# A swapped copy of q stored beside k and q, and the context's k loaded pair by pair

## The chip, the core and the metric

The kernel runs on one core of one Trainium2 chip. The core has TensorE (PE, with its weight loads as PEld), VectorE (DVE), ScalarE (ACT), GpSimd (POOL) and SyncE (SP), and 16 DMA engines that carry the transfers which SP and ACT issue. The metric is the device time of one execution in microseconds (us), lower is better.

## The reference

Two layers over 1024 latent tokens (a grid of 16 rows by 64 columns) with 256 context tokens, width 1024, all in f32. Layer 0 is gated grouped-query attention; layer 1, the one that the change touches, is gated neighbourhood attention with 16 heads of 64: each latent token attends to a window of 8 rows by 16 columns and to all 256 context tokens.

```
q, k, v, g = split(h @ w_in)                       # for latent and for context tokens
s_loc = q . k_window * scale + rpb[head, row offset, column offset]
s_ctx = q . k_ctx * scale
p     = softmax(concat(s_loc, s_ctx))
o     = p_loc @ v_window + p_ctx @ v_ctx
x     = x + gate * ((o * silu(g)) @ w_out)
return rms_norm(x, final_g)
```

## The kernel before, in words

The program has five blocks, one after the other; the change touches the last two.

**Precision.** A matmul operand in f32 is carried as two parts, a high one (rounded to the matmul's type) and a low one (the rest). A projection is three matmuls: high by high, low by high, high by low (L1483 to L1485). A head has only 64 dimensions, so the scores do it in two matmuls over all 128 rows: a stored row block has the high part of k or q in rows 0 to 63 and the low part in rows 64 to 127. `q1 . k` gives high by high plus low by low; with the halves of q exchanged (`q2`), `q2 . k` gives the two mixed products (L1878, L1879).

**Projections (`out_and_second_projections`).** 24 column tiles of 128 columns are computed: n = 0 to 7 are q (head pairs), 8 to 15 k, 16 to 23 the gate; v follows. A q tile is 2 chunks of 24 matmuls over 512 tokens, a k tile has a third chunk for the context's 256 tokens. Before tile n starts, PE waits for the weights of tile n, split into parts (`w2l`), and for the eviction of tile n-2 (`evicted`). The weights of two tiles come as one load of 1 MB (`weights`, L1342). ACT splits the high part of the weights of tile n (L1569) and after that evicts tile n-2 (`out`, L1579 for q, L1587 and L1590 for k); for n = 8 and 10 it splits v weights between the two (L1604). DVE does the low parts in the same order. So eviction of tile n-2 stands behind the weights of tile n on ACT and on DVE.

SP's queue holds, in the order of the code: for even n, the weights of the next pair of tiles; then the stores of tile n; after tiles 2 and 3 also a 1 MB load of v weights (L1352). A tile of q is evicted into one of three stage slots (`p_stage`, high half and low half of the slot), and `store` writes it to DRAM with four transfers of 256 KB: high or low part, head a of the pair. A transfer takes 64 rows of the stage, for all four column strips, in pieces of 1 KB. A slot is used again once `stored[slot]` has counted its transfers.

The DRAM layout of k and q is `kq_scratch[pair, strip, 128 rows, 1536 columns]`: 2 x 512 columns of k, 2 x 256 of q, so 6 KB a row. The context's k is `k_ctx_scratch[16 heads, 128, 256]`.

**Attention (`neighbourhood_and_out`).** 32 units u: 4 strips of 16 columns by 8 head pairs. A unit has four steps p (two heads by two halves of the rows). In a step PE computes 128 x 640 scores (`scores`), DVE adds the bias and takes the maximum (L2017), ACT exponentiates (L1950), PE transposes (`turn`, L1890), ACT and DVE evict in two parts, PE multiplies by v (`product`). From step 36 on, so from unit 9, PE also does the output projection of the strip before (`out_project`); every fourth unit ends a tile of 128 tokens, whose norm is taken by ACT and DVE, stored (L1984) and whose successor's x is loaded (L1980), 512 KB each, by ACT's queue.

SP's queue, unit by unit: `kq_in` (the 768 KB of k and q, then two transfers of 128 KB that bring the same q's rows 64 to 127 into rows 0 to 63 of `q_swapped` and the other way round), `bias_in` twice (384 KB each), `vg_in` (four transfers of v of 128 KB with 32 rows each, v of the context 256 KB, gate 128 KB). In front of unit 0 stands one load of the context's k for all heads, 2 MB in pieces of 1 KB (L1856). `vg_in(u)` waits until unit u-2 has been multiplied by v, and `kq_in(u+1)` stands behind it. There are two slots for k and q and for v, three for the bias.

Of the kernel before, what the change touches and what calls it, by code (L numbers as in the profile page):

```python
# [17 lines left out]
F32 = mybir.dt.float32  # L18
F32R = mybir.dt.float32r
# [1174 lines left out]
def out_and_second_projections(c, io, consts, mod, qk, hi, lo, wa, w1, w_out, w, w_out1):  # L1194
# [35 lines left out]
    with c.scope():  # L1230
# [59 lines left out]
        def stored_by(i):  # L1290

            return sum(16 if o >= item(2 * KT) else 64 for o in range(i % 3, i, 3))

# [22 lines left out]
        with c.block() as block:  # L1316
            @block.sync
            def _(sp):
# [36 lines left out]
                def store(n, j=0):  # L1355
# [9 lines left out]
                    for low in range(2):  # L1365
                        for a in range(2):
                            from_ = stage[64 * a:64 * a + 64, slot, low * NLAT:low * NLAT + width].bitcast(F32)
                            if KT <= n and j == 0:
                                to = io["kc"][2 * (n - KT) + a, 64 * low:64 * low + 64, :]
                            else:  # L1370
                                at = 2 * STRIP_KEYS + 256 * a if n < KT else STRIP_KEYS * a + 256 * (j - 1)
                                to = io["kq"][n % KT, :, 64 * low:64 * low + 64, at:at + 256].rearrange("s p n -> p s n")
                                from_ = from_.rearrange("p (s n) -> p s n", s=STRIPS)
                            sp.dma_start(to, from_).then_inc(stored[slot], 16)

                def v_store(u):
# [372 lines left out]
def neighbourhood_and_out(c, io, consts, w_hi, w_lo):  # L1749
# [3 lines left out]
    with c.scope((0, 139.5)):  # L1753
        kc = c.sb("k_ctx", [P, NH, NCTX], F32R)
        kq, vs = c.sb("kq_strip", [P, 2, 2 * STRIP_KEYS + 512], F32R), c.sb("v_strip", [P, 2, 6, 256], F32R)
        qx = c.sb("q_swapped", [P, 2, 512], F32R)
        g = c.sb("gate_in1", [P, 3, 256])
# [8 lines left out]
    with c.scope():  # L1766
        S, TB = c.ps("nS", [P, 2, 512]), c.ps("nTB", [P, 2, 512])
        O, acc = c.ps("nO", [P, 2, 512]), c.ps("nacc", [P, 2, 512])
        kcl, gl, zero = c.sem("k_ctx_in"), c.sem("gain_in"), c.sem("bias_zeroed")
        qkl, vl = [c.sem(f"qk_in{i}") for i in range(2)], [c.sem(f"v_in{i}") for i in range(2)]  # L1770
# [51 lines left out]
        with c.block() as block:  # L1822
            @block.sync
            def _(sp):
# [8 lines left out]
                def kq_in(u):  # L1833
# [3 lines left out]
                    sp.dma_start(kq[:, slot, :].bitcast(F32), io["kq"][i, s]).then_inc(qkl[slot], 16)  # L1837
                    for b in range(2):
                        sp.dma_start(qx[64 * b:64 * b + 64, slot, :].bitcast(F32),
                                     io["kq"][i, s, 64 * (1 - b):64 * (1 - b) + 64, 2 * STRIP_KEYS:]).then_inc(qkl[slot], 16)  # L1840

# [12 lines left out]
                for u in range(UNITS):  # L1854
                    if u == 0:
                        sp.dma_start(kc[:, :, :].bitcast(F32), io["kc"].rearrange("h p n -> p h n")).then_inc(kcl, 16)  # L1856
                    kq_in(u)
# [7 lines left out]
            def _(pe):  # L1865
                def scores(p):
                    s, i, a, f, slot = place(p)
                    if p == 0:
                        pe.wait_ge(kcl, 16)
                    if p % 4 == 0:  # L1870
                        pe.wait_ge(qkl[slot], 48 * (p // 8 + 1))
                    if p:
                        pe.wait_ge(mxd, p)
                    at = 256 * a + f * P
                    q1, q2 = kq[:, slot, 2 * STRIP_KEYS + at:2 * STRIP_KEYS + at + P], qx[:, slot, at:at + P]
                    for at, loc, ctx, n in pieces(f):
# [222 lines left out]
def backbone(nc, io, stop=None):  # L2099
    with ExitStack() as stack:  # L2100
# [13 lines left out]
        io["gd"] = scratch("gate_scratch", [KT, P, T])  # L2114
        io["kq"] = scratch("kq_scratch", [PAIRS, STRIPS, P, 2 * STRIP_KEYS + 2 * 256])
        io["kc"] = scratch("k_ctx_scratch", [NH, P, NCTX])
        io["vd"] = scratch("v_scratch", [PAIRS, 4, GRID_W, 4, 4 * ND])
# [68 lines left out]
```

## Time and profile before

| | us |
|---|---|
| median of 3 runs | 1786.4 (1784.12 to 1795.12) |
| the profiled execution | 1790.98 |
| its span | 1788.9 |
| TensorE busy | 1622.4 (91% of the span) |
| VectorE, ScalarE, GpSimd busy | 799.0, 782.9, 310.7 |
| mean granted TensorE clock | 0.958 of full speed |

Stages of the span: up to about 895 us layer 0 and its output projection; 880 to 968 us the q tiles of layer 1, 968 to 1109 the k tiles, 1109 to 1176 the gate tiles, then v until 1293; from 1297 the attention of layer 1 (strip 0 until 1404, units 8 to 31 until 1742) and the last tiles until 1789. The page of the profile also gives the span in 40 slices: TensorE is at nine tenths or more in nearly all slices up to 1290 us and lower in the last quarter, where the DMA engines are the busiest (150 to 260 GB/s).

### The profile page before, as it was taken

The numbers are of one execution on the slowest core, as the hardware profiler recorded it, in microseconds if no ns is written. First come the engines' busy times: TensorE is split into PE (matmuls) and PEld (weight loads), VectorE is DVE, ScalarE is ACT, GpSimd is POOL, SyncE is SP. The second block draws the span as 40 slices with busy tenths as digits, with TensorE's granted clock in tenths as the row PEclk, the third lists the DMA queues.
The fourth block names the chain that finished last, engine by engine and source line by source line (L and its number), as shares of the span: only waits on it lengthen the run. The fifth ranks groups of instructions, "written<-read, shape, count | busy, mean of one in ns | idle before, by whom it ended". The sixth has DMA issues, their size and how long they took to land. (4 is left out here: it accounts for less than half of the span.)

```text
span 1788.9 us, 26339 instructions
## 1 busy us (share of the span) xinstructions
PE 1622.4 (91%) x9936; PEld 1398.4 (78%) x9936; DVE 799.0 (45%) x1866; ACT 782.9 (44%) x1802; POOL 310.7 (17%) x331
## 2 busy tenths in 40 slices
PE   7799999998999999899999998999958998779876
PEld 3177778897899999788788886899847887778764
DVE  1612211216888888644323322102136675556551
ACT  4211222216777777655512212112136775567551
POOL 0202110001222111100200000046003332223220
PEclk9899999999999999999999999999969998899888
DMA  7456411317111540142155576253399877787852
GB/s 279 145 165 187 122 45 51 123 64 228 29 21 22 157 157 16 55 127 82 59 175 155 176 210 197 101 171 93 92 256 256 238 239 209 197 224 201 220 127 59
DMA packets 188177, 256.17 MB, mean 143 GB/s; under 512 B 33954, under 2 KB 144116, under 8 KB 188020
## 3 DMA queue, kind: packets, MB, share of 16 engines
q1 hardware_dynamic: 185876, 246.10, 46.8%
q10 hardware_dynamic: 2176, 8.39, 2.0%
q8 instruction: 80, 1.31, 0.3%
q14 instruction: 45, 0.37, 0.1%
HBM read 193.62 MB, written 76.66 MB: 151 GB/s over the span
## 5 line engine op out<-in xcount | busy, mean ns | idle before, releaser
L2017 DVE CUSTOM_DVE_ANT_0 nprob<-nS,bias_sets 128x640 f32<-128x640 f32 x128 | 105.4, 823 | 171.4 <-PE nS L1879 85.7
L1483 PE MATMUL p<-h_hi,w_hi 128*128 128x512 f32 (+1 forms) x448 | 169.4, 378 | 10.2 <-ACT g_stage L1597 4.2
L1484 PE MATMUL p<-h_lo,w_hi 128*128 128x512 f32 (+1 forms) x448 | 168.8, 377 | 0.0
L1485 PE MATMUL p<-h_hi,w_lo 128*128 128x512 f32 (+1 forms) x448 | 168.5, 376 | 0.0
L600 PE MATMUL pp<-h_hi,w_hi 128*128 128x512 f32 (+1 forms) x432 | 157.1, 364 | 8.6 <-PEq L124 8.6
L1959 ACT CAST npt_hi<-nTB 128x256 fp32r<-128x256 f32 (+1 forms) x256 | 100.1, 426 | 144.5 <-PE nTB L1890 143.6
L601 PE MATMUL pp<-h_lo,w_hi 128*128 128x512 f32 (+1 forms) x432 | 154.0, 356 | 0.0
L602 PE MATMUL pp<-h_hi,w_lo 128*128 128x512 f32 (+1 forms) x432 | 154.0, 356 | 0.0
L1109 ACT ACTIVATE prob<-S,nm,qk_inv 128x512 f32<-128x512 f32 (+1 forms) x208 | 146.3, 706 | 8.3 <-DVE nm L1045 8.3
L1063 DVE TENSOR_TENSOR ptlo<-TB,pthi 128x512 fp32r<-128x512 f32 (+1 forms) x192 | 114.7, 598 | 29.7 <-ACT pthi L1121 27.9
L1121 ACT CAST pthi<-TB 128x512 fp32r<-128x512 f32 (+1 forms) x192 | 99.2, 517 | 63.1 <-PE TB L990 62.7
L1878 PE MATMUL nS<-k_ctx,kq_strip 128*128 128x128 f32 (+1 forms) x192 | 51.5, 284 | 81.0 <-DMA q_swapped<-kq_scratch 77.3
L1038 DVE TENSOR_REDUCE mx<-S 128x1 f32<-128x512 f32 (+1 forms) x208 | 116.8, 580 | 16.0 <-PE S L982 14.6
L2030 DVE TENSOR_TENSOR npt_lo<-nTB,npt_hi 128x256 fp32r<-128x256 f32 (+1 forms) x256 | 114.7, 483 | 18.7 <-ACT npt_hi L1959 17.4
L1950 ACT ACTIVATE nprob<-nprob,nnm 128x640 f32<-128x640 f32 x128 | 107.0, 836 | 26.9 <-DVE nnm L2017 26.0
L990 PE MATMUL TB<-ident,prob 128*128 128x128 f32 x672 | 108.7, 275 | 1.8 <-ACT prob L1109 0.9
L600 PEld LDWEIGHTS pp<-h_hi,w_hi 128*128 128x128 f32 x432 | 82.6, 191 | 32.8 <-issue 22.1
L1878 PEld LDWEIGHTS nS<-k_ctx,kq_strip 128*128 128x128 f32 x192 | 38.7, 202 | 88.4 <-DMA q_swapped<-kq_scratch 58.3
L1890 PE MATMUL nTB<-ident,nprob 128*128 128x128 f32 x640 | 100.8, 291 | 7.6 <-DVE npt_lo L2030 6.7
L1915 PE MATMUL nO<-npt_hi,v_strip 128*128 128x256 f32 (+1 forms) x384 | 107.1, 308 | 0.0
L1483 PEld LDWEIGHTS p<-h_hi,w_hi 128*128 128x128 f32 x448 | 84.9, 190 | 27.5 <-issue 9.6
L667 ACT CAST w_hi<-w_raw 128x1024 fp32r<-128x1024 f32 x16 | 16.8, 1048 | 202.9 <-PE pp L602 179.2
(228 smaller groups left out, 4306.6 us busy)
## 6 DMA issues: line engine op xcount, KB each, us to landing
kq_scratch<-p_stage SPq DMA_DIRECT2D x96, 256.0 KB, 4.0
kq_strip<-kq_scratch SPq DMA_DIRECT2D x32, 768.0 KB, 6.4
bias_sets<-bias_scratch SPq DMA_DIRECT2D x64, 384.0 KB, 8.3
v_strip<-v_scratch SPq DMA_DIRECT2D x128, 128.0 KB, 3.1
wmod<-in_mod_w SPq DMA_DIRECT2D x24, 512.0 KB, 4.5
wside<-in_mod_w SPq DMA_DIRECT2D x12, 1024.0 KB, 5.0
bias_scratch<-bias_wide_scratch SPq DMA_DIRECT2D x16, 768.0 KB, 10.9
w_raw<-in_na_w_in SPq DMA_DIRECT2D x11, 1024.0 KB, 7.7
```

Source lines behind the costliest of these rows:

```text
L600: pe.matmul(acc, whi[:, k, ws], hi[:, k, a:a + width], start=(k == 0), stop=False)
L601: pe.matmul(acc, whi[:, k, ws], lo[:, k, a:a + width], start=False, stop=False)
L602: last = pe.matmul(acc, wlo[:, k, ws], hi[:, k, a:a + width], start=False, stop=(k == KT - 1))
L990: last = pe.transpose(TB[:, no % 2, b * P:(b + 1) * P], prob[:, p % 5, a + b * P:a + (b + 1) * P], consts["ident"][:, :])
L1038: dve.tensor_reduce(mx[:, p % 5, k:k + 1], S[:, score_bank(p, k), 0:n], AX, ALU.max).then_inc(mxd, 1)
L1063: dve.tensor_tensor(lo[:, blocks, :], TB[:, no % 2, 0:n].rearrange("p (b q) -> p b q", q=P), hi[:, blocks, :], ALU.subtract).then_inc(lod, 1)
L1109: act.activation(prob[:, p % 5, a:a + n], S[:, score_bank(p, k), 0:n], ACT.Exp, bias=nm[:, p % 5:p % 5 + 1], scale=q_scale(h - 1, p) if p ...
L1483: pe.matmul(ps[:, bank, 0:width], whi[:, k, ws], hi[:, k, a:a + width], start=(k == 0), stop=False)
L1484: pe.matmul(ps[:, bank, 0:width], whi[:, k, ws], lo[:, k, a:a + width], start=False, stop=False)
L1485: last = pe.matmul(ps[:, bank, 0:width], wlo[:, k, ws], hi[:, k, a:a + width], start=False, stop=(k == KT - 1))
L1915: pe.matmul(to[:, at:at + width], stat, hi[:, 256 * j + at:256 * j + at + width], start=first, stop=False)
L2030: dve.tensor_tensor(ptlo[:, p // 2 % 2, to, :], TB[:, k, 0:n * P].rearrange("p (b q) -> p b q", q=P), pthi[:, p // 2 % 2, to, :], ALU.subt ...
```

## The change

The scratch row of k and q grows from 1536 to 2048 columns (6 to 8 KB). `store` of a q tile writes every piece twice: to its own half of the rows and, 512 columns further on, to the other half. The semaphore counts of the stage slots follow (128 for a q tile in place of 64; `item(KT)` is the first item of the k tiles). In the attention `q_swapped` is gone: one transfer of 1 MB (128 rows of 8 KB) brings k, q and swapped q of a unit, and PE waits for 16 counts instead of 48. The context's k is laid out by pair, and each of the first eight units loads its own pair, 256 KB in pieces of 2 KB, with a semaphore for each pair. Bytes loaded by the attention are the same as before; bytes stored by the projections are 8 MB more.

```
 def stored_by(i):
-    return sum(16 if o >= item(2 * KT) else 64 for o in range(i % 3, i, 3))
+    return sum(128 if o < item(KT) else 64 if o < item(2 * KT) else 16 for o in range(i % 3, i, 3))
 # store(n, j), for low in range(2), for a in range(2):
-    to = io["kc"][2 * (n - KT) + a, 64 * low:64 * low + 64, :]
+    to = io["kc"][n - KT, 64 * low:64 * low + 64, a, :]
 ...
     sp.dma_start(to, from_).then_inc(stored[slot], 16)
+    if n < KT:
+        to = io["kq"][n, :, 64 * (1 - low):64 * (1 - low) + 64, at + 512:at + 768].rearrange("s p n -> p s n")
+        sp.dma_start(to, from_).then_inc(stored[slot], 16)
 # neighbourhood_and_out
-    kq = c.sb("kq_strip", [P, 2, 2 * STRIP_KEYS + 512], F32R)
-    qx = c.sb("q_swapped", [P, 2, 512], F32R)
+    kq = c.sb("kq_strip", [P, 2, 2 * STRIP_KEYS + 1024], F32R)
-    kcl = c.sem("k_ctx_in")
+    kcl = [c.sem(f"k_ctx_in{i}") for i in range(PAIRS)]
 # kq_in
     sp.dma_start(kq[:, slot, :].bitcast(F32), io["kq"][i, s]).then_inc(qkl[slot], 16)
-    for b in range(2):
-        sp.dma_start(qx[64 * b:64 * b + 64, slot, :].bitcast(F32),
-                     io["kq"][i, s, 64 * (1 - b):64 * (1 - b) + 64, 2 * STRIP_KEYS:]).then_inc(qkl[slot], 16)
 # SP's loop over units
-    if u == 0:
-        sp.dma_start(kc[:, :, :].bitcast(F32), io["kc"].rearrange("h p n -> p h n")).then_inc(kcl, 16)
+    if u < PAIRS:
+        sp.dma_start(kc[:, 2 * u:2 * u + 2, :].bitcast(F32), io["kc"][u]).then_inc(kcl[u], 16)
 # scores
-    if p == 0:
-        pe.wait_ge(kcl, 16)
+    if p % 4 == 0 and s == 0:
+        pe.wait_ge(kcl[i], 16)
-        pe.wait_ge(qkl[slot], 48 * (p // 8 + 1))
+        pe.wait_ge(qkl[slot], 16 * (p // 8 + 1))
-    q1, q2 = kq[:, slot, 2 * STRIP_KEYS + at:2 * STRIP_KEYS + at + P], qx[:, slot, at:at + P]
+    q1, q2 = kq[:, slot, at:at + P], kq[:, slot, at + 512:at + 512 + P]   # at now has the 2 * STRIP_KEYS
```

SP's queue before, from the weights of tiles 2 and 3 to those of tiles 6 and 7 (L1342 a pair's weights, L1352 v weights, L1374 stores; x8 is two q tiles of four):

```order
L1342 DMA w_raw<-in_na_w_in 128x8x256
L1374 DMA kq_scratch<-p_stage 64x4x256 x8
L1342 DMA w_raw<-in_na_w_in 128x8x256
L1374 DMA kq_scratch<-p_stage 64x4x256 x4
L1352 DMA wv_raw_8826<-in_na_w_in 128x8x256
L1374 DMA kq_scratch<-p_stage 64x4x256 x4
L1352 DMA wv_raw_8829<-in_na_w_in 128x8x256
L1342 DMA w_raw<-in_na_w_in 128x8x256
```

The same queue now, of which this is the middle: the weights of tiles 4 and 5, the stores of tile 2, and the first v weights (L1377 is the store to the other half):

```order
L1342 DMA w_raw<-in_na_w_in 128x8x256
L1374 DMA kq_scratch<-p_stage 64x4x256
L1377 DMA kq_scratch<-p_stage 64x4x256
L1374 DMA kq_scratch<-p_stage 64x4x256
L1377 DMA kq_scratch<-p_stage 64x4x256
L1374 DMA kq_scratch<-p_stage 64x4x256
L1377 DMA kq_scratch<-p_stage 64x4x256
L1374 DMA kq_scratch<-p_stage 64x4x256
L1377 DMA kq_scratch<-p_stage 64x4x256
L1352 DMA wv_raw_8826<-in_na_w_in 128x8x256
```

Eight stores of 256 KB now stand where four stood, for each of the eight q tiles; between the weights of tiles 4, 5 and those of tiles 6, 7 there are 16 instead of 8. Everything after the q tiles stands in the order in which it stood.

SP's queue at the start of the attention before, units 0 and 1 (context's k, k and q, swapped q, bias, v, v of the context, gate):

```order
L1856 DMA k_ctx<-k_ctx_scratch 128x16x256
L1837 DMA kq_strip<-kq_scratch 128x1536
L1839 DMA q_swapped<-kq_scratch 64x512 x2
L1830 DMA bias_sets<-bias_scratch 128x768 x2
L1847 DMA v_strip<-v_scratch 32x1024 x4
L1849 DMA v_strip<-v_ctx_scratch 128x512
L1852 DMA gate_in_13363<-gate_scratch 128x256
L1837 DMA kq_strip<-kq_scratch 128x1536
```

And now:

```order
L1855 DMA k_ctx<-k_ctx_scratch 128x512
L1839 DMA kq_strip<-kq_scratch 128x2048
L1832 DMA bias_sets<-bias_scratch 128x768 x2
L1846 DMA v_strip<-v_scratch 32x1024 x4
L1848 DMA v_strip<-v_ctx_scratch 128x512
L1851 DMA gate_in_13394<-gate_scratch 128x256
L1855 DMA k_ctx<-k_ctx_scratch 128x512
L1839 DMA kq_strip<-kq_scratch 128x2048
```

In front of unit 0's k and q stand 256 KB instead of 2 MB; the other 1.75 MB stand in front of the k and q of units 1 to 7. A unit has one transfer for k and q instead of three.

## Rows read from the trace of the kernel before

**Rows 1.** Page, part 4: the chain that ended last, by line.
```profile
DMA q_swapped<-kq_scratch 7%; PE nTB L1890 3%; PE nS L1879 2%; PE nS L1878 2%; PE nO L1916 2%; PE nO L1915 2%; DMA x_strip<-x_scratch 1%; PE nacc L1927 1%; SPq L1849 1%; PE nacc L1929 1%; PE nacc L1928 1%; SPq L1847 1%; PE nO L1905 1%; ACT x_work L1974 0%; ACT L1976 0%
```
**Rows 2.** Waits: who, for whom: us in total, times, longest.
```profile
ACT w_hi L1569 <- DMA w_raw<-in_na_w_in: 118.2, 9, 15.1
...
PE nS L1878 <- DMA q_swapped<-kq_scratch: 77.3, 12, 22.1
...
DVE nprob L2017 <- DMA bias_sets<-bias_scratch: 69.2, 14, 10.3
```
**Rows 3.** Windows: length, busy of PE, PEld, DVE, ACT, POOL, clock, DMA share, GB/s.
```profile
921.67:941.72 20.05, 20.05 (x90) 16.63 (x89) 2.81 (x9) 2.03 (x3) 0.00 (x0) 1.00 0.85 262
945.66:961.08 15.42, 15.42 (x69) 12.78 (x68) 2.81 (x9) 2.03 (x3) 0.00 (x0) 1.00 0.69 205
...
1108.00:1112.00 4.00, 3.31 (x8) 2.67 (x9) 1.23 (x1) 2.46 (x5) 0.00 (x0) 0.50 0.64 183
...
1297.00:1404.00 107.00, 73.04 (x538) 69.69 (x538) 58.40 (x168) 60.67 (x151) 26.85 (x42) 0.84 0.98 254
1404.00:1742.00 338.00, 286.72 (x2022) 268.39 (x2023) 199.59 (x553) 209.82 (x509) 98.36 (x145) 0.91 0.76 206
```
**Rows 4.** Timeline of SP's queue in the q tiles: start, us, line, transfers issued.
```profile
921.67 2.93 SPq L1374 DMA_DIRECT2D kq_scratch<-p_stage  x4
...
933.35 0.89 SPq L1342 DMA_DIRECT2D w_raw<-in_na_w_in  x1
945.66 7.55 SPq L1374 DMA_DIRECT2D kq_scratch<-p_stage  x8
...
967.90 6.96 SPq L1374 DMA_DIRECT2D kq_scratch<-p_stage  x8
```
**Rows 5.** Timeline of ACT there; in brackets its idle time before and who ended it.
```profile
917.75 1.05 ACT L1569 CAST w_hi<-w_raw 128x1024 fp32r<-128x1024 f32 x1 [12.86 <-DMA w_raw<-in_na_w_in]
...
941.74 1.05 ACT L1569 CAST w_hi<-w_raw 128x1024 fp32r<-128x1024 f32 x1 [15.09 <-DMA w_raw<-in_na_w_in]
...
946.38 1.05 ACT L1569 CAST w_hi<-w_raw 128x1024 fp32r<-128x1024 f32 x1 [2.60 <-PE p L1485]
...
961.10 1.05 ACT L1569 CAST w_hi<-w_raw 128x1024 fp32r<-128x1024 f32 x1 [12.69 <-DMA w_raw<-in_na_w_in]
...
968.14 1.05 ACT L1569 CAST w_hi<-w_raw 128x1024 fp32r<-128x1024 f32 x1 [3.20 <-PE p L1485]
...
982.09 1.05 ACT L1569 CAST w_hi<-w_raw 128x1024 fp32r<-128x1024 f32 x1 [11.92 <-DMA w_raw<-in_na_w_in]
```
**Rows 6.** Timeline of DVE at tile 10 and of PE at tile 18.
```profile
987.52 2.73 DVE L1696 TENSOR_TENSOR p_stage<-p,p_stage 128x256 fp32r<-128x256 f32 x8
...
1108.69 0.76 PE L1483 MATMUL p<-h_hi,w_hi 128*128 128x512 f32 x1 [4.20 <-ACT g_stage L1597]
```
**Rows 7.** The chain in order of time, strip 0: start, us, what.
```profile
1301.50 13.05 DMA q_swapped<-kq_scratch
...
1404.17 0.58 PE nS L1878
```
**Rows 8.** The same chain, first and last of the five long q_swapped pieces after it.
```profile
1479.33 13.82 DMA q_swapped<-kq_scratch
...
1711.54 14.33 DMA q_swapped<-kq_scratch
```
**Rows 9.** Timeline of DVE at the first of these five.
```profile
1494.87 0.82 DVE L2017 CUSTOM_DVE_ANT_0 nprob<-nS,bias_sets 128x640 f32<-128x640 f32 x1 [9.83 <-DMA bias_sets<-bias_scratch]
```
**Rows 10.** DMA issues, unit 17 (gate at 1508.79, k and q 1509.26): count, KB, landing.
```profile
kq_strip<-kq_scratch SPq DMA_DIRECT2D x1, 768.0 KB, 5.3
bias_sets<-bias_scratch SPq DMA_DIRECT2D x2, 384.0 KB, 7.3
q_swapped<-kq_scratch SPq DMA_DIRECT2D x2, 128.0 KB, 6.6
gate_in<-gate_scratch SPq DMA_DIRECT2D x1, 128.0 KB, 2.7
```

More of the change, by code:

```diff
@@ L1754, in neighbourhood_and_out @@
         kc = c.sb("k_ctx", [P, NH, NCTX], F32R)
-        kq, vs = c.sb("kq_strip", [P, 2, 2 * STRIP_KEYS + 512], F32R), c.sb("v_strip", [P, 2, 6, 256], F32R)
-        qx = c.sb("q_swapped", [P, 2, 512], F32R)
+        kq, vs = c.sb("kq_strip", [P, 2, 2 * STRIP_KEYS + 1024], F32R), c.sb("v_strip", [P, 2, 6, 256], F32R)
         g = c.sb("gate_in1", [P, 3, 256])
@@ L1768, in neighbourhood_and_out @@
         O, acc = c.ps("nO", [P, 2, 512]), c.ps("nacc", [P, 2, 512])
-        kcl, gl, zero = c.sem("k_ctx_in"), c.sem("gain_in"), c.sem("bias_zeroed")
+        kcl, gl, zero = [c.sem(f"k_ctx_in{i}") for i in range(PAIRS)], c.sem("gain_in"), c.sem("bias_zeroed")
         qkl, vl = [c.sem(f"qk_in{i}") for i in range(2)], [c.sem(f"v_in{i}") for i in range(2)]
@@ L1867, in scores @@
                     s, i, a, f, slot = place(p)
-                    if p == 0:
-                        pe.wait_ge(kcl, 16)
+                    if p % 4 == 0 and s == 0:
+                        pe.wait_ge(kcl[i], 16)
                     if p % 4 == 0:
-                        pe.wait_ge(qkl[slot], 48 * (p // 8 + 1))
+                        pe.wait_ge(qkl[slot], 16 * (p // 8 + 1))
                     if p:
                         pe.wait_ge(mxd, p)
-                    at = 256 * a + f * P
-                    q1, q2 = kq[:, slot, 2 * STRIP_KEYS + at:2 * STRIP_KEYS + at + P], qx[:, slot, at:at + P]
+                    at = 2 * STRIP_KEYS + 256 * a + f * P
+                    q1, q2 = kq[:, slot, at:at + P], kq[:, slot, at + 512:at + 512 + P]
                     for at, loc, ctx, n in pieces(f):
@@ L2114, in backbone @@
         io["gd"] = scratch("gate_scratch", [KT, P, T])
-        io["kq"] = scratch("kq_scratch", [PAIRS, STRIPS, P, 2 * STRIP_KEYS + 2 * 256])
-        io["kc"] = scratch("k_ctx_scratch", [NH, P, NCTX])
+        io["kq"] = scratch("kq_scratch", [PAIRS, STRIPS, P, 2 * STRIP_KEYS + 4 * 256])
+        io["kc"] = scratch("k_ctx_scratch", [PAIRS, P, 2, NCTX])
         io["vd"] = scratch("v_scratch", [PAIRS, 4, GRID_W, 4, 4 * ND])
```

## The prediction, made before the changed kernel ran

> **What bounds the kernel now.** I read the page's chain first. Its largest single entry is the transfer of `q_swapped` [rows 1], so the change aims at something that does set time. The table of waits says who pays: PE before the scores 77.3 us, and beside it DVE 69.2 us for the bias [rows 2]. The two belong together, since the bias stands behind swapped q in the same queue. The windows then separate two regimes. In strip 0 (1297 to 1404) the DMA engines are busy 0.98 of the time at 254 GB/s and PE 73 of 107 us; later their share is 0.76 and PE works 287 of 338 us [rows 3]. So strip 0 is bound by the transfers; after it PE's own work is the bound, apart from five places where the chain rests 13.8 to 14.3 us on one swapped q [rows 8].
>
> The reader should look as closely at the place where the new stores go. There PE is busy all the time (20.05 of 20.05 us at clock 1.00, [rows 3]), so anything late shows in full. Is something nearly late? Yes: ACT waits 118.2 us for weights [rows 2], and its split of them comes just before PE needs them. For tile 6 the weights end ACT's wait at 941.74; the eviction of tile 4 follows behind them and ends when SP starts its store, 945.66; PE is through with tile 5 just before 946.38, where ACT was released by it [rows 4, 5]. The margin is about 0.5 us. For tile 8: 961.10, 967.90, and PE through at 968.1 [rows 4, 5]: 0.2 us. For tile 4: 917.75 and 921.67, against 946.4 - 21.8 = 924.6 (two q tiles are 968.14 - 946.38 = 21.8): 2.9 us.
>
> **The change, part by part.**
>
> *a) The added stores: 32 issues of 256 KB, 1 MB more per q tile, all in front of weights in the same queue.* Four issues take SP 2.93 us [rows 4], so eight take 5.9. What a megabyte costs the DMA engines: from store 2 to the landing of tile 6's weights they moved 20.05 us x 262 GB/s = 5.25 MB in 0.85 x 20.05 = 17.0 busy us [rows 3], so 3.4 us per stored MB (1.05 MB) at full share and 4.0 at the observed pace. I take 3.7. Lower bound 2.9, SP's issue alone; upper bound 4.5, a lower pace with 16 stores in a row.
>
> - Tile 4 has one more MB in front: weights at 917.8 + 3.7 = 921.5, eviction of tile 2 3.9 us later, 925.4. PE wants 924.6. Late by 0.8.
> - Tile 6: from the start of store 2 to the weights took 20.1 us; two more MB make it 27.5: 925.4 + 27.5 = 952.9, eviction of tile 4 at 956.8. PE wants 925.4 + 21.8 = 947.2. Late by 9.6.
> - Tile 8: from store 4 to the weights took 15.4 us with the engines busy 0.69 of it, 10.6 us [rows 3]. With 7.2 more they are busy 17.8, at a share of 0.9 in 19.7 us. The eviction of tile 6 comes 6.8 later: 26.5 against 21.8. Late by 4.7.
> - Tile 10: 982.09 - 967.90 = 14.2 becomes about 19.7; then to the end of DVE's eviction (987.52 + 2.73 = 990.25, 8.2 later) [rows 5, 6]: 27.9, against two k tiles at 5/4 of a q tile's columns, about 27.4. Late by 0.5, and hidden behind the next term.
> - After an idle time PE is slow. Behind a gap of 4.2 us [rows 6] the granted clock was 0.50, so 1.2 GHz instead of 2.4, and the 3.31 busy us of that window did half their work [rows 3]. I take 2.2 us per restart. The one of tile 6 lies inside the wait of tile 8, the one of tile 8 counts.
> - k tiles: the same queue is tight there too, and starts later against PE. 1 us.
>
> Sum 0.8 + 9.6 + 4.7 + 2.2 + 1.0 = 18.3 us. With the lower price (2.9) tile 4 is covered and it is about 11; with the upper, 25.
>
> *b) The merged transfer, strip 0.* In unit 17 the 768 KB of k and q land at 1509.3 + 5.3 = 1514.6, the gate before them at 1508.8 + 2.7 = 1511.5, so they took 3 us; the two swapped parts, issued around 1510, land at 1516.6 in the mean, 2 us behind, and the last nearly 3 [rows 10]. That is 256 KB in a time in which the strip's rows move 768. At the strip's rate they need 1.0 us. As landings 1 to 1.9 us are saved; the engines, which already work on the bias meanwhile, are relieved of less. I take 0.8 per unit, 6.4 over eight units. Bounds 0 (the same bytes) and 1.9.
>
> The Trainium skill (SBUF — State Buffer, "Door 1: The DMA port swizzle") says a transfer of 64 rows reaches only 8 of 16 ports, and the advice there is one transfer of 128 rows. Rows 10 agree in direction. By the rule 256 KB would go at half the rate and the merging be worth 1.0 us in landing, not 1.9.
>
> *c) The context's k.* Unit 0 waits until 1314.6 [rows 7] behind 2 MB. With 0.25 MB in front it may start some 7 us earlier. But in strip 0 the queue is the bound, and units 1 to 7 then carry 0.25 MB each: at 254 GB/s [rows 3] 1 us per unit, 7 us by unit 8. It is given back. I leave 0.6 for longer pieces. Strip 0 together: 7 us, bounds 2 and 13.
>
> *d) The merged transfer at the five tile ends.* Swapped q lands at 1479.33 + 13.82 = 1493.15 [rows 8], and DVE starts at 1494.87, released by the bias [rows 9]. So the bias, which comes at most 1.7 us after q, is the next thing late: what q gains beyond that counts only if the bias gains too. The bytes in front of the bias stay. I take 1.2 us for each, 6 us, bounds 0.5 and 2.5 each (2.5 and 12). That SP issues two transfers less is hidden, since the transfers queue for 14 us.
>
> *e) Free.* The other units: PE's work covers their transfers, landed 7.3 us after issue with the bias [rows 10] while a unit takes 338 / 24 = 14 us [rows 3]. If that cover went, each would cost what strip 0's do. Scores read the same tiles from other columns: same matmuls.
>
> **Sum.** 18.3 - 7 - 6 = +5.3 us. The profiled execution took 1790.98 (span 1788.9 and 2.1 around it), so 1796.3. It was 4.6 above the median of the runs; against the median 1786.4 it is **1792**.
>
> **The rivals.**
>
> 1. *The stores are hidden.* For it: over whole q tiles the DMA share is 0.69 to 0.85, not 1. It needs 2 MB more to cost less than the margin of 0.5 us at tile 6, or the weights to overtake the stores. Against it: SP issues in order, and its own time (2.9 us per tile) is already more than that. Half hidden: 5 to 8 us lost, 13 won, 1780; wholly: 1773.
> 2. *Slower: the bytes decide in the attention.* The bias is behind the same bytes as before, and only its landing matters: then strip 0 gives 2 us and the five places 0.5 each, 4.5 in all. It decides where the engines work on the bias during the swapped q anyway, which its landing only 0.7 us after the mean of q's [rows 10] speaks for. 18.3 - 4.5: 1800; with the upper price of the stores 1807.
> 3. *Slower: 8 KB rows.* Rows of q and k now lie 8 KB apart, strips of a pair 1 MB, both powers of two. If the 1 KB pieces then went a quarter slower, each stored MB would cost 0.9 us more, 10 us in the q tiles and about as much in the k tiles, whose queue has no reserve: 1812. The DMA: Bandwidth & Descriptors page of the Trainium skill, "Latency and other measured facts", tells of such losses from a pitch of 512 KB up. Against it stands that weights at a pitch of 16 KB come at a normal rate within the 262 GB/s of rows 3. No run here shows the 1 MB pitch.
> 4. *Faster: the whole queue loosens.* If transfers of 64 rows slow their neighbours as well, strip 0 could lose 2 us per unit (from (1404.2 - 1314.6) / 8 = 11.2 [rows 7] to PE's busy 73 / 8 = 9.1 [rows 3]) and the tile ends 3 each: 16 + 15 won. With half of a) lost, 1786 - 22: 1764.
>
> **How the numbers follow.** My forecast (the q tiles stall at 6 and 8, the attention gains 8 to 20): 0.50, with its own range 1781 to 1803. Rival 1: 0.15, 1770 to 1782. Rival 2: 0.20, 1798 to 1808. Rival 3: 0.05. Rival 4: 0.10, 1755 to 1770. A measurement of this kernel tells about 1% from no change, so below 1768.5 is faster and above 1804.3 slower. Faster: nine tenths of rival 4 and a little of rival 1: 0.11. Slower: 0.4 of rival 2, rival 3, a tenth of mine: 0.17. Same: 0.72. The range leaves out rival 4, rival 3 and the ends of rival 2: 1774 to 1806.
>
> **What would show it.** In the q tiles PE would have gaps in front of tiles 6 and 8, of 8 to 11 and 3 to 6 us, released by DVE's low part of the eviction, and ACT's waits for weights would grow by some 25 us; if PE shows no gap before 1000 us, a) is wrong. The attention, from its first transfer to unit 8, would take about 100 us instead of 107, with unit 0 starting 7 us earlier. At the tile ends the chain would rest 12 to 13 us on the strip of k and q, or on the bias, at the same five places. If the chain leaves them, d) is too small; if they stay 14 us long, rival 2 is right. What would overturn the forecast most easily is the price of a stored MB, which enters five times.

## The result and the profile after

| | us |
|---|---|
| before, median of 13 runs | 1786.2 (1778.6 to 1795.1) |
| after, median of 13 runs | 1799.6 (1795.9 to 1807.1) |
| ratio | 1.0079, 95% interval 1.0061 to 1.0098 |
| span of the profiled executions | before 1788.9, after 1797.6 |

By the ratio the kernel is 14 us slower, 0.8% (13.4 us by the medians): inside the range and within the 1% that I had called no change, but on the slower side of the forecast. The starts of PE's tiles and units show where the time went. The table is worked out from the first matmul of each q, k and gate tile and of each unit.

| us | before | after | difference |
|---|---|---|---|
| q tiles (0 to 7) | 88.2 | 108.2 | +20.0 |
| tiles 8 to 17 | 140.7 | 148.4 | +7.7 |
| gate tiles from 18, v | 183.3 | 182.7 | -0.6 |
| last v to unit 0 | 22.7 | 16.7 | -6.0 |
| units 0 to 8 | 100.8 | 92.0 | -8.8 |
| units 9 to 30 | 310.4 | 303.7 | -6.7 |
| rest | 63.0 | 62.1 | -0.9 |

Up to tile 0 both run the same code, and the profiled execution of after needed 3.8 us more for it. The attention scatters too: four executions of other kernels that load it as before (`stores_only`, `stores_half`, `rows_8kb`, `before_weights_early`) had 402 to 408 us from unit 0 to unit 31, the one tabled has 411. So the size of the gain is better taken from the medians of the experiments.

Waits of PE in the new kernel, 895 to 1150 us: who waited for whom, us in total, times, longest.

```profile
PE p L1486 <- DVE p_stage L1690: 11.4, 2, 9.5
PE p L1486 <- DVE p_stage L1699: 8.7, 5, 3.1
PE p L1486 <- issue: 5.4, 1, 5.4
PE p L1486 <- ACT g_stage L1600: 3.4, 1, 3.4
```

28.9 us of idle PE, where the kernel before has 7.7 us there and nothing in the q tiles. The timeline of PE shows the two large ones, in front of tiles 6 and 8 (start, length, line; in brackets the idle time before and who ended it). I had foretold 8 to 11 and 3 to 6 us:

```profile
961.77 0.76 PE L1486 MATMUL p<-h_hi,w_hi 128*128 128x512 f32 x1 [9.50 <-DVE p_stage L1690]
...
991.86 0.55 PE L1486 MATMUL p<-h_hi,w_hi 128*128 128x256 f32 x1 [5.38 <-issue]
```

The second has no releaser by the profile, but it starts 0.09 us after DVE ends the eviction of tile 6 (990.10 + 1.67 = 991.77). The matmul at 961.77 takes 0.76 us, those before it 0.39. The timeline of ACT shows what is late in both cases, the weights of tiles 4, 6, 8 and 10 (compare [rows 5]):

```profile
926.19 1.05 ACT L1572 CAST w_hi<-w_raw 128x1024 fp32r<-128x1024 f32 x1 [17.48 <-DMA w_raw<-in_na_w_in]
...
957.74 1.04 ACT L1572 CAST w_hi<-w_raw 128x1024 fp32r<-128x1024 f32 x1 [27.27 <-DMA w_raw<-in_na_w_in]
...
985.01 1.05 ACT L1572 CAST w_hi<-w_raw 128x1024 fp32r<-128x1024 f32 x1 [23.32 <-DMA w_raw<-in_na_w_in]
...
1015.71 1.05 ACT L1572 CAST w_hi<-w_raw 128x1024 fp32r<-128x1024 f32 x1 [24.95 <-DMA w_raw<-in_na_w_in]
```

SP's queue between the evictions of tile 4 and of tile 6 (16 stores and then the weights of tiles 8 and 9; nine lines of 16 left out):

```profile
961.65 0.59 SPq L1374 DMA_DIRECT2D kq_scratch<-p_stage  x1
962.28 0.62 SPq L1377 DMA_DIRECT2D kq_scratch<-p_stage  x1
962.94 0.63 SPq L1374 DMA_DIRECT2D kq_scratch<-p_stage  x1
963.61 1.19 SPq L1377 DMA_DIRECT2D kq_scratch<-p_stage  x1
964.84 1.14 SPq L1374 DMA_DIRECT2D kq_scratch<-p_stage  x1
966.02 1.07 SPq L1377 DMA_DIRECT2D kq_scratch<-p_stage  x1
...
976.19 0.95 SPq L1377 DMA_DIRECT2D kq_scratch<-p_stage  x1
977.19 1.33 SPq L1342 DMA_DIRECT2D w_raw<-in_na_w_in  x1
```

The first three issues take 0.6 us, the rest 1.04 on average: (977.19 - 961.65) / 16 = 0.97 us per store over all. The windows from the first store of a pair to the arrival of the next weights (columns as in [rows 3]), and the two parts of the attention:

```profile
961.65:984.98 23.33, 23.21 (x91) 18.93 (x92) 2.69 (x9) 0.03 (x1) 0.00 (x0) 0.88 0.80 225
991.79:1015.68 23.89, 23.82 (x122) 20.96 (x123) 2.69 (x9) 0.00 (x0) 0.00 (x0) 0.94 0.78 220
1327.70:1421.70 94.00, 71.36 (x538) 68.07 (x538) 57.65 (x166) 60.01 (x150) 26.11 (x41) 0.86 0.96 286
1421.70:1750.00 328.30, 280.79 (x2018) 262.86 (x2019) 199.74 (x554) 209.99 (x511) 98.32 (x145) 0.93 0.73 213
```

From the first transfer to unit 8 the attention now takes 94 us at 286 GB/s, before 107 us at 254; the units from 8 to 31 take 328 us with a DMA share of 0.73, before 338 with 0.76 [rows 3]. Waits of PE from 1300 to 1800, against 77.3 us on `q_swapped` [rows 2], and the chain's pieces at the five tile ends, against [rows 8]:

```profile
PE nS L1877 <- DMA kq_strip<-kq_scratch: 54.0, 7, 16.2
```

```profile
1494.76 13.55 DMA kq_strip<-kq_scratch
1550.95 14.15 DMA kq_strip<-kq_scratch
1606.70 14.21 DMA kq_strip<-kq_scratch
1664.33 14.10 DMA kq_strip<-kq_scratch
1721.46 13.96 DMA kq_strip<-kq_scratch
```

### The profile page after: what moved, and what is told of

It reads as the page before. It is cut to its first block and busy times, and to the rows that moved or that the text cites. A ratio compares the mean times of both kernels' runs of the same rounds, so it can differ in the third digit from the quotient of the medians.

```text
span 1797.6 us, 26314 instructions
## 1 busy us (share of the span) xinstructions
PE 1623.1 (90%) x9936; PEld 1396.4 (78%) x9936; DVE 799.8 (44%) x1866; ACT 782.8 (44%) x1802; POOL 309.0 (17%) x331
## 3 DMA queue, kind: packets, MB, share of 16 engines
q10 hardware_dynamic: 2176, 8.39, 1.9%
## 5 line engine op out<-in xcount | busy, mean ns | idle before, releaser
L1121 ACT CAST pthi<-TB 128x512 fp32r<-128x512 f32 (+1 forms) x192 | 99.2, 517 | 63.1 <-PE TB L990 62.5
L1038 DVE TENSOR_REDUCE mx<-S 128x1 f32<-128x512 f32 (+1 forms) x208 | 116.7, 580 | 16.7 <-PE S L982 15.4
L2029 DVE TENSOR_TENSOR npt_lo<-nTB,npt_hi 128x256 fp32r<-128x256 f32 (+1 forms) x256 | 114.6, 483 | 18.0 <-ACT npt_hi L1958 16.8
L1674 DVE TENSOR_TENSOR w_lo<-w_raw,w_hi 128x1024 fp32r<-128x1024 f32 x22 | 26.9, 1223 | 190.6 <-ACT w_hi L1572 190.6
L1572 ACT CAST w_hi<-w_raw 128x1024 fp32r<-128x1024 f32 x22 | 23.0, 1048 | 197.0 <-DMA w_raw<-in_na_w_in 156.8
L667 ACT CAST w_hi<-w_raw 128x1024 fp32r<-128x1024 f32 x16 | 16.8, 1048 | 203.9 <-PE pp L602 180.0
```

The source lines that it names most:

```text
L1038: dve.tensor_reduce(mx[:, p % 5, k:k + 1], S[:, score_bank(p, k), 0:n], AX, ALU.max).then_inc(mxd, 1)
L2029: dve.tensor_tensor(ptlo[:, p // 2 % 2, to, :], TB[:, k, 0:n * P].rearrange("p (b q) -> p b q", q=P), pthi[:, p // 2 % 2, to, :], ALU.subt ...
```

## The experiments

Ratios are against the kernel before, with the 95% interval; the stages are those of the table above, with the stage of the gate tiles and v left out. From `split_128_rows` on, and in `stores_half`, tile 0 took 13.5 us in the profiled execution and 11.9 in the others; nothing in their edits touches it, so 1.6 us of their q tiles aren't the edits'.

| kernel | median | ratio | q tiles | 8 to 17 | v to unit 0 | units 0-8 | units 9-30 | rest |
|---|---|---|---|---|---|---|---|---|
| stores_only | 1817.1 | 1.0158 (1.0128 to 1.0187) | 108.0 | 149.5 | 23.0 | 95.2 | 312.5 | 62.7 |
| stores_half | 1799.2 | 1.0074 (1.0041 to 1.0108) | 100.0 | 142.8 | 22.9 | 94.6 | 307.8 | 63.1 |
| rows_8kb | 1785.9 | 0.9994 (0.9976 to 1.0012) | 88.2 | 141.7 | 23.3 | 96.5 | 311.0 | 62.7 |
| loads_only | 1775.3 | 0.9933 (0.9910 to 0.9955) | 88.5 | 141.0 | 16.3 | 98.5 | 308.1 | 63.4 |
| before_weights_early | 1774.2 | 0.9930 (0.9914 to 0.9945) | 88.1 | 132.0 | 22.5 | 96.1 | 310.1 | 62.8 |
| before_early_kc_pair | 1773.2 | 0.9920 (0.9900 to 0.9940) | 88.1 | 132.0 | 17.7 | 98.3 | 307.9 | 63.4 |
| early_kc_whole | 1763.5 | 0.9869 (0.9840 to 0.9899) | 88.1 | 132.0 | 23.1 | 88.3 | 307.0 | 62.8 |
| weights_early | 1760.9 | 0.9857 (0.9842 to 0.9872) | 88.1 | 132.0 | 17.1 | 93.4 | 304.1 | 62.9 |
| split_128_rows | 1766.5 | 0.9886 (0.9858 to 0.9913) | 89.7 | 132.0 | 17.8 | 96.1 | 309.8 | 62.6 |
| kq_first | 1745.2 | 0.9762 (0.9731 to 0.9793) | 89.7 | 132.0 | 16.0 | 92.0 | 288.5 | 67.7 |
| out_store_late | 1707.7 | 0.9554 (0.9524 to 0.9583) | 89.7 | 132.0 | 16.8 | 94.3 | 257.0 | 54.2 |
| x_over_16_engines | 1693.8 | 0.9467 (0.9431 to 0.9504) | 89.7 | 132.0 | 12.3 | 88.7 | 257.3 | 47.1 |

### The stores alone

`stores_only` is the kernel before with the second stores and 8 KB rows; the attention loads what it loaded before, from the wider rows.

```
+ if n < KT:
+     to = io["kq"][n, :, 64 * (1 - low):64 * (1 - low) + 64, at + 512:at + 768].rearrange("s p n -> p s n")
+     sp.dma_start(to, from_).then_inc(stored[slot], 16)
  ...   # the counts of the stage slots, as in the changed kernel
  # kq_in: the old three transfers, with the columns cut at 2 * STRIP_KEYS + 512
```

> The kernel before with the 32 added stores (scratch rows of 8 KB), while the attention still loads rows of 6 KB and the two q_swapped transfers, and the context's k in one piece. My theory: the q tiles lose what the changed kernel's trace shows from the first q tile to tile 18 (228.9 us before, 256.7 after), so +22 to +28 us. Rival 1, the stores are hidden: +0 to +8. If rival 3 (pitch) matters in the loads too, the attention in this kernel is slower than before.

Measured: +28 us (1.0158), with q tiles of 108.0 us and tiles 8 to 17 of 149.5, as in the changed kernel. The whole loss is that of the stores, and it is larger than my 18.3.

### The attention's loads alone

`loads_only` is the changed kernel without the second stores. The scratch rows stay 6 KB; the one transfer of 8 KB per row runs on into the next row. It leaves out swapped q: the second matmul of a score takes the next row's first columns in its place, with the same bytes and matmuls.

```
- to = io["kq"][n, :, 64 * (1 - low):..., at + 512:at + 768]...   # and its dma_start
+ wide = bass.AP(io["kq"].tensor, start, [[row, P], [1, row + 512]])   # row = 2 * STRIP_KEYS + 512
+ sp.dma_start(kq[:, slot, :].bitcast(F32), wide).then_inc(qkl[slot], 16)
```

> The changed kernel without the added stores: the scratch keeps its rows of 6 KB, and the one transfer of 128 x 8 KB per unit reads 2 KB on into the next row, so the swapped q is not what it should be and the output differs from the reference; same transfers, same bytes loaded. My theory: the attention gains what the changed trace shows, about 20 us, and nothing is lost before: -17 to -22 us. Rival 2, the bytes decide: -5 us or less.

Measured: -12 us (0.9933), less than the 17 to 22 that I expected from the new kernel's trace. I had compared stages of single executions, and the tabled one of before has a longer attention than the four others (411 against 402 to 408). With the stores' +28 this makes +16 where +14 was measured. The two parts add up, and the prediction's 13 us for the attention is right as a sum.

### Rows of 8 KB

`rows_8kb` is the kernel before with a scratch row of 2048 columns, the last 512 unused.

```
- io["kq"] = scratch("kq_scratch", [PAIRS, STRIPS, P, 2 * STRIP_KEYS + 2 * 256])
+ io["kq"] = scratch("kq_scratch", [PAIRS, STRIPS, P, 2 * STRIP_KEYS + 4 * 256])
```

> The kernel before with scratch rows of 8 KB of which 6 KB are used, no added stores, three transfers for k and q. My theory: the same within 0.4% of before. Rival 3 (power-of-two pitch slows stores and loads): the k tiles 5 to 10 us longer, the attention too.

Measured: 0.9994 (0.9976 to 1.0012). A pitch of 8 KB between rows and 1 MB between strips costs nothing here, for stores and for loads. My rival 3 falls.

### Half of the added stores

`stores_half` is `stores_only` with the condition `if n < KT and low == 0`: two stores more per q tile instead of four.

> stores_only with swapped copies of the high parts alone, 16 added stores instead of 32. By the margins of the q tiles the loss is not proportional: 0.5 MB more per tile leaves tile 4 covered, makes tile 6 late by about 7 minus margins 3.5 = 3 to 5 us, tile 8 by 1 to 3, and the k tiles little: +6 to +12 us, against +28 for all of them. A plain price per byte would give +14.

Measured: +13 us (1.0074, so 7 to 19), of which 11.8 in the q tiles, 1.6 of these in tile 0 and so not by the stores. That is about half of `stores_only`, just above the 6 to 12 that I expected and close to the +14 of a plain price per byte. A margin that had to be used up first would have made it less than half, but the interval is too wide to tell that apart. Twelve stores stand in front of the weights of tiles 6 and 8 there, between the 8 of before and the 16 of `stores_only`.

### The weights a tile earlier

If the stores hurt only because the weights stand behind them, weights issued one tile earlier take the whole loss away.

```
- if n % 2 == 0 and n // 2 + 1 < NT // 2:
-     weights(n // 2 + 1)
+ if n == 0:
+     weights(1)
+ elif n % 2 and (n + 1) // 2 + 1 < NT // 2:
+     weights((n + 1) // 2 + 1)
```

> The changed kernel with the weights of a pair issued one tile earlier, in front of the stores of the odd tile instead of behind them. If the loss is weights queued behind 16 stores, most of the 28 us goes: 8 stores less in front is 1 MB x 3.7 us x 2 per pair, the gaps before tiles 6 and 8 close, and the kernel is 10 to 20 us faster than before (about 1770). If the loss is the DMA engines' work or the stage slots, it stays near 1799.

> The kernel before with the same reordering alone. PE had no gap before the k tiles there and some 6 us of gaps from tile 13 to 18: 0 to -5 us.

Measured: the changed kernel with it 1760.9 (-39 us against the changed kernel), the kernel before with it 1774.2 (-12.5). Against before, the changed kernel with it is 25 us faster, more than the 10 to 20 that I expected. The q tiles take 88.1 us in both, and PE waits for nothing between 895 and 1290. ACT's wait for the weights in that stretch of the changed kernel:

```profile
ACT w_hi L1574 <- DMA w_raw<-in_na_w_in: 19.2, 2, 10.1
```

against 156.8 us without the edit (these nine waits, too, lie all between 895 and 1290):

```profile
ACT w_hi L1572 <- DMA w_raw<-in_na_w_in: 156.8, 9, 27.3
```

So 8 MB more of stores cost nothing where the order of the queue lets them: the loss is one of order. On the kernel before I had expected 0 to 5 us; it is 12.5, 8.7 of them in tiles 8 to 17 (140.7 to 132.0, ten tiles at PE's pace) and 2.4 in the gate tiles and v. Each of its waits there is short in the table of waits (7.7 us in all); what I had left out is the slow clock behind them. Tile 18, behind the wait of 4.2 us and at a granted clock of 0.50 [rows 3], took 13.2 us instead of 10.9.

### Which part of the attention's change gains

Both kernels have the early weights, so that the stores don't disturb. `early_kc_whole` is the changed kernel with the context's k as before, one load of 2 MB; `before_early_kc_pair` is the kernel before with the context's k by pair.

```
- if u < PAIRS:
-     sp.dma_start(kc[:, 2 * u:2 * u + 2, :].bitcast(F32), io["kc"][u]).then_inc(kcl[u], 16)
+ if u == 0:
+     sp.dma_start(kc[:, :, :].bitcast(F32), io["kc"].rearrange("h p n -> p h n")).then_inc(kcl, 16)
```

> weights_early with the context's k back in one transfer of 2 MB in front of unit 0. In weights_early unit 0 starts 17.1 us after the last projection. My theory (c): unit 0 starts some 6 us later, and strip 0's units get it back, since the queue moves the same bytes: within 3 us of weights_early (0.9857 of before), strip 0 shorter by 4 to 7 us. Rival: the pair-by-pair load is where the gain comes from: 5 to 8 us slower.

> before_weights_early with only the context's k loaded pair by pair, three transfers for k and q kept. My theory: within 3 us of before_weights_early (0.993 of before). Rival: 5 to 8 us faster than it. With early_kc_whole it makes a table of two by two: merged transfer by k of the context.

| ratio to before | context's k whole | by pair |
|---|---|---|
| three transfers of k, q, swapped q | 0.9930 | 0.9920 |
| one transfer | 0.9869 | 0.9857 |

Down the columns the merged transfer gives 0.0061 and 0.0063, 11 us; along the rows the context's k gives 0.0010 and 0.0012, 2 us, less than the intervals. The stages show why: by pair unit 0 starts 5 to 6 us earlier (17 against 23 us), and units 0 to 8 take 2.2 and 5.1 us longer (98.3 against 96.1, 93.4 against 88.3). Most of it is given back, as the prediction said in c).

### Is it the number of rows, or the number of transfers?

`split_128_rows` is `weights_early` with the 1 MB transfer cut in two, k and q (6 KB a row) and swapped q (2 KB a row), both over all 128 rows: 128 rows are kept, one transfer is added.

```
+ for c0, c1 in ((0, 2 * STRIP_KEYS + 512), (2 * STRIP_KEYS + 512, 2 * STRIP_KEYS + 1024)):
+     sp.dma_start(kq[:, slot, c0:c1].bitcast(F32), io["kq"][i, s, :, c0:c1]).then_inc(qkl[slot], 16)
```

> weights_early with the unit's 1 MB in two transfers, both over 128 rows: k and q 6 KB a row, swapped q 2 KB a row. If the merging gains because 128 rows use the engines better than 64, this is as fast as weights_early within 3 us (0.9857 of before). If it gains because one transfer stands where three stood (issue and completion), about two thirds of the 11 to 13 us come back: 1768 or so.

Measured: 0.9886 (0.9858 to 0.9913), between `weights_early` (0.9857) and `before_early_kc_pair` (0.9920), and its interval overlaps those of both. Inconclusive: it gives back about half of the gain. The median, 1766.5, lies nearer to the 1768 that the number of transfers would give than to `weights_early`, but perhaps both count. Whether 64-row transfers are slow by themselves stays open.

### What the tile ends wait for

The five tile ends stayed the largest loss. From the start of unit 14 to that of unit 15, and so from 18, 22, 26 and 30, the changed kernel takes 18.6 to 19.4 us, and 11.1 to 13.8 from most others there. `kq_first` is `weights_early` with SP's queue reordered: k, q and the first bias of unit u+1 are issued in front of v and gate of unit u instead of behind them.

```
  for u in range(UNITS):
+     if u + 1 < UNITS:
+         kc_in(u + 1)
+         kq_in(u + 1)
+         bias_in(2 * u + 2)        # those of unit 0 stand in front of the loop
-     ...                           # kc_in, kq_in and both bias_in of unit u
      vg_in(u)
+     if u + 1 < UNITS:
+         bias_in(2 * u + 3)
```

> weights_early with SP's queue in the attention reordered: k and q and the first bias of unit u+1 in front of v and gate of unit u, which are needed later. If the five waits at the tile ends and strip 0's come from what stands in front of k and q in the queue (0.9 MB of v and gate, and 4 us of SP's issue), the waits shrink from 7 to 8 us to under 3: 15 to 30 us faster than weights_early. If v then comes late for the products, they only move: within 5 us of it.

Measured: 0.9762 (0.9731 to 0.9793), 16 us better than `weights_early`, but the wait isn't gone. The tile-end unit now takes 11.3 us and the next one 18.7 to 19.3, since PE's products wait instead for the semaphore that v and gate share, on which the gate comes last. Waits of PE in `kq_first`, 1300 to 1750:

```profile
PE nO L1925 <- DMA gate_in<-gate_scratch: 33.4, 11, 5.9
PE nS L1888 <- DMA kq_strip<-kq_scratch: 15.5, 1, 15.5
```

Whatever stands in SP's queue after a tile end is late, and not only one tensor. What else is issued there? The timeline of ACT's queue in `weights_early`, at the tile end at the start of unit 14:

```profile
1449.40 0.71 ACTq L1985 DMA_DIRECT2D out<-x_work  x1
1450.14 0.62 ACTq L1981 DMA_DIRECT2D x_strip<-x_scratch  x1
```

Two transfers of 512 KB, whose DRAM side is 8 rows of the grid by 16 columns (`tile_rows`). Near the end of the span nothing of SP's moves, and the chain of the kernel before rests twice on the second of them:

```profile
1752.65 10.10 DMA x_strip<-x_scratch
1767.86 10.13 DMA x_strip<-x_scratch
```

The store was issued 0.66 us before the load, so these 10.1 us move both, 1.05 MB. The window has the DMA engines busy 0.40 of the time at 104 GB/s, under half of the 254 that strip 0 gets [rows 3]:

```profile
1752.65:1762.75 10.10, 5.16 (x23) 3.94 (x21) 0.00 (x0) 0.00 (x0) 0.00 (x0) 0.96 0.40 104
```

`x_over_16_engines` is `weights_early` with both DRAM sides written as 128 plain rows. It leaves out the order of the strips: the x that is added and the place of the output are those of other tokens, the bytes the same.

```
- act.dma_start(x[:, :], tile_rows(io["x1"], tile)).then_inc(xl, 16)
+ act.dma_start(x[:, :], io["x1"][tile * P:(tile + 1) * P, :]).then_inc(xl, 16)
- act.dma_start(tile_rows(io["out"][0], tile), work[:, :]).then_inc(st, 16)
+ act.dma_start(io["out"][0, tile * P:(tile + 1) * P, :], work[:, :]).then_inc(st, 16)
```

> weights_early in which ACT's load of x and store of the output at a tile's end take 128 rows in the order of memory instead of 8 groups of 16 rows; it leaves out the order of the strips, so the output differs. The bytes are the same. If the waits of 7 to 8 us at the five tile ends come from the two 512 KB transfers lying on half of the DMA engines, the units there (18.4 to 20.2 us) become 13 to 16: 15 to 30 us faster than weights_early. If they come from the bytes alone: 0 to 5 us.

Measured: 0.9467 (0.9431 to 0.9504), 67 us below `weights_early`, by nothing but the shape of 16 transfers; I had expected 15 to 30. All tile-end units take 11.3 to 11.5 us. The 19.6 us from ACT's two issues on, first in `weights_early` and then in `x_over_16_engines` (columns as before):

```profile
1449.40:1469.00 19.60, 11.74 (x86) 10.52 (x84) 9.58 (x28) 8.70 (x23) 4.79 (x7) 0.91 0.91 221
```

```profile
1444.38:1464.00 19.62, 19.05 (x146) 17.93 (x145) 15.06 (x43) 13.77 (x36) 7.42 (x11) 1.00 0.86 288
```

With the 8-by-16 shape the DMA engines are busier (0.91 against 0.86) and move less (221 against 288 GB/s), and PE works 11.7 instead of 19.1 us. The page's queue of these transfers (q10: packets, MB, share of 16 engines) again in this order:

```profile
q10 hardware_dynamic: 2176, 8.39, 2.0%
```

```profile
q10 hardware_dynamic: 2304, 8.39, 1.4%
```

Same bytes, 2.0% of 1758.9 us against 1.4% of 1691.6: 35 against 24 us of all 16 engines. These 11 us of engine time don't explain 67 us of the kernel. What fits is where the packets go. The Trainium skill (DMA: Bandwidth & Descriptors, "Why a DMA increments its semaphore by 16 and not by 1") says that the number of engines that carry a transfer is the largest up to 16 that divides the slowest dimension of both sides, and that they are the lowest-numbered ones. A slowest dimension of 8 would put both transfers on the same 8 engines, where the pieces of SP's transfers then queue.

The traces agree on the number. A transfer has 128 packets of 4 KB and some small ones: 2176 / 16 = 136 packets with the 8-by-16 shape and 2304 / 16 = 144 with plain rows, so 8 small ones against 16. By the packets' times at the end of the span of the kernel before, 8 of them are under way at once for 5.4 of the two transfers' 9.2 us, and never more than 10. In `x_over_16_engines` it is 14 to 18 for 2.6 of 3.1 us. The same two transfers there, at a DMA share of 0.90 where it was 0.40:

```profile
1668.90:1672.10 3.20, 3.20 (x16) 2.65 (x15) 0.00 (x0) 0.00 (x0) 0.00 (x0) 1.00 0.90 328
```

The last store of the kernel before, alone, takes 4.5 us, half of what the two take together, so the two share their 8 engines. That SP's pieces wait on these same engines is inferred: no view here shows the engines by number.

The last kernel keeps the right order of strips and separates the two transfers in time: `out_store_late` is `kq_first` with the output stored four steps after the next x is loaded. It changes two things at once, the order (x first, then the output) and the distance.

```
- for p in range(END):
+ for p in range(END + 4):
...
      if done and done[1] == 1 and done[2] == PAIRS - 1:
-         x_out(done[0])
+         act.wait_ge(outd, done[0] + 1)
          if done[0] + 1 < TILES:
              x_in(done[0] + 1)
+     done = o_step(p - 8)
+     if done and done[1] == 1 and done[2] == PAIRS - 1:
+         x_out(done[0])
```

> kq_first with the store of the output four steps later than the load of the next x. There k and q no longer wait at tile ends, but the products wait for v and gate, 33.4 us in 11 waits. If the two 512 KB transfers of ACT crowd v out, the store's absence halves this: 5 to 15 us faster than kq_first (1745). If v's place in the queue is what counts: within 3 us.

Measured: 0.9554 (0.9524 to 0.9583), 1707.7 us: it leaves nothing out and is 79 us faster than the kernel before and 92 us faster than the changed one. Against `kq_first` it is 37 us, where I had expected 5 to 15. The tile-end units and those behind them take 11.1 to 11.3 us. ACT's queue at a tile end, the window from there on, and PE's two longest sums of waits (1280 to 1700):

```profile
1455.28 0.60 ACTq L1990 DMA_DIRECT2D x_strip<-x_scratch  x1
1466.25 0.69 ACTq L1993 DMA_DIRECT2D out<-x_work  x1
```

```profile
1455.28:1475.00 19.72, 19.15 (x146) 18.03 (x145) 15.15 (x43) 13.98 (x36) 7.42 (x11) 1.00 0.93 264
```

```profile
PE nS L1888 <- DMA kq_strip<-kq_scratch: 16.3, 1, 16.3
PE nO L1925 <- DMA gate_in<-gate_scratch: 7.1, 4, 3.6
```

The same shapes, 11 us apart, are hidden behind PE's work; together they are not. 6 of the 37 us come after the last scores (from there to the end 52.0 us in `kq_first` and 45.8 here). There the two are again issued 0.6 us apart, and the x that the next tile waits for stands first, so these 6 us are the order's and not the distance's. How the rest divides between the two isn't shown. What is left against `x_over_16_engines` (14 us) lies in the last stage (54.2 against 47.1), where nothing hides them, and before unit 9.

## Why the prediction was right, and where it was off

**The frame held.** PE waits in front of tiles 6 and 8 for evictions that stand behind late weights, the attention gives back less than that, and the sum is a small loss. The forecast was +5.3 us, measured +14. That the time lies inside the range is partly the width of the range: 1799.6 also lies in rival 2's 1798 to 1808, so the number alone would not have told the two apart. The experiments do.

**a) was mis-sized: 18.3 us, measured 28.** By tile, against the lengths of the tiles in the new trace:

- Tile 4: 0.8 predicted, 2.0 measured (tile 3 takes 12.9 instead of 10.9).
- Tile 6: 9.6 predicted, 9.7 measured (tile 5 takes 20.5 us).
- Tile 8: 4.7 predicted, 8.3 measured (tiles 6 and 7 take 30.1 us instead of 21.8). This is the largest error. "With 7.2 more they are busy 17.8, at a share of 0.9 in 19.7 us": it took 984.98 - 961.65 = 23.3 us, at a share of 0.80. The engines' work was nearly right (0.80 x 23.3 = 18.7 us); that they would fill their idle time was wrong. I had let them set the pace and taken SP's issue at 2.93 us for four [rows 4]; but the first issues of a run are the short ones. With 16 in a row an issue costs 0.97 us, the weights can't be issued before 15.5 us, and land 7.8 us later. 15.5 + 7.8 = 23.3. My own rows had this: eight issues in 7.55 and 6.96 us [rows 4], so 0.94 and 0.87 each. 16 x 0.94 and the 7.8 us from there to the weights' landing would have given 22.9; so would 15.4 and two MB at the 3.7 us that I used at tile 6 (22.8). Whether SP itself is that slow or is held back by what it has issued isn't shown; with the DMA engines busy 0.80 of the time it is not their full load. The eviction behind it took the 6.8 us that I had given it.
- Tile 10: 19.7 predicted, 1015.68 - 991.79 = 23.9 measured, for the same reason. "Late by 0.5, and hidden" became a wait of 3.1 us, and tiles 8 and 9 take 4.5 us more than before, where 2.2 were predicted for the clock behind tile 8's wait.
- k and gate tiles from 10 on: 1 predicted, 3.2 measured.
- The clock: in front of tile 6 PE stood 9.5 us, and the granted clock of tile 6 was 0.79 as a mean: 0.50 (1.2 GHz) until 965.77 and 1.00 (2.4 GHz) from 967.77 on; tile 6 took 13.7 instead of 10.9, 2.8 us against the 2.2 that I took. As foreseen, this one lay inside the wait of tile 8.

The clock during tile 6 (window as above):

```profile
961.77:975.45 13.68, 13.68 (x49) 11.01 (x49) 2.57 (x9) 0.00 (x0) 0.00 (x0) 0.79 0.82 224
```

My upper bound, 25 us, wasn't wide enough either, though its price of 4.5 us per stored MB was: here two more MB cost 23.3 - 15.4 = 7.9 us, 4.0 each. What the bound left out is that the engines' idle time stays idle. All added stores have the same size, so these runs can't tell a price per issue from a price per MB. With 23.3 in place of 19.7 at tile 8 and tile 10's wait of 3.1 us the sum would have been 18.3 + 3.6 + 3.1 = 25, and the total +12.

**b) to d) were right in sum: 13 us, measured 12** (`loads_only`), and 11 for the merged transfer alone. Unit 0 starts 6.0 us earlier (7 predicted). The context's k gives its bytes back in strip 0 (c). The parts are less sure than their sum. Strip 0 gains what b) says: with the merged transfer units 0 to 8 are 7.8 and 4.9 us shorter (96.1 to 88.3, 98.3 to 93.4), against 6.4. The five tile-end units become 1.0 us shorter each, from 19.8 to 18.8 in the mean, against the 1.2 of d); but between the kernels with early weights it is only 0.5 and 0.3 us, and in `loads_only` 0.4, so d) was probably too large. One of my signs was badly chosen, though. I wrote that the chain would rest 12 to 13 us on the strip at these places, and that 14 us would mean rival 2. It rests 13.6 to 14.2 us, 14.0 in the mean. Before it was 13.8 in the mean, and from 12.6 to 14.8: [rows 8] has only the first and the last of the five. But the length of that piece is from issue to landing, and as the issue moves with the rest of the queue, it doesn't tell whether PE waits less; the units' lengths do. ACT's waits for weights grew by 38.6 us (118.2 to 156.8), not 25.

**The rivals.** Rival 1 (stores hidden) is wrong for this order of the queue and exactly right for another (`weights_early`: 88.1 us for the q tiles). Rival 2 (4.5 us won) falls with the gain of 11 us at unchanged bytes. Rival 3 falls with `rows_8kb`, whose interval allows 2 us of loss at most where I had expected 5 to 10 in the k tiles alone. Rival 4 (the queue loosens) doesn't happen by this change. I had taken the tile ends for a matter of SP's transfers, as in d); they are a matter of ACT's two transfers, which the change doesn't touch, and worth 47 us of units 9 to 30 (304 in `weights_early`, 257 in `x_over_16_engines`).

## What to carry to other kernels

Before adding stores to a queue, look at what stands behind them: here 8 MB more cost 28 us with the next weights behind them and nothing with the weights one tile earlier. Price a run of transfers twice, by bytes and by issues, with an issue at its price in a long run, and take the larger; don't count on the engines to fill the idle time that they show. Where several tensors of one queue are late at the same moment, look at what another queue issues there: the shape of two small transfers (512 KB in 8 groups each) held up everything else for 7 us, and issuing them in the other order and 11 us apart was worth more than the whole change.

## What I had not expected of the hardware

- SP's issue of a 256 KB transfer takes 0.6 us for the first three, and 0.97 us on average over 16 in a row, while the DMA engines are busy 0.80 of the time.
- Two transfers of 512 KB whose DRAM side is 8 by 16 rows, issued one behind the other with nothing else under way, have their packets under way for 9.2 us (DMA share 0.40, 104 GB/s), and as plain rows for 3.1 us (0.90, 328 GB/s). Beside SP's transfers the 8-by-16 shape lowers what the core moves in the next 20 us from 288 to 221 GB/s while the engines' busy share rises from 0.86 to 0.91.
- Issuing them costs ACT more as well. In the timeline of `x_over_16_engines` the same two issues take 0.38 and 0.45 us, against 0.71 and 0.62 above:

```profile
1444.38 0.38 ACTq L1985 DMA_DIRECT2D out<-x_work  x1
1444.79 0.45 ACTq L1981 DMA_DIRECT2D x_strip<-x_scratch  x1
```

- Short waits of PE cost more than their length: the kernel before loses 7.7 us by the table of waits of tiles 8 to 23, and 11 us by the lengths of these stages against those of `before_weights_early`.
